# The last expert pass: rows of the other passes are summed into x before the last weight slot, and the pass's own result is gated from its bank

## The diff under test

The gathers are started at slot 1 of the last pass instead of slot 4. ACT scales `x` by ALPHA (slots 3 and 4) and weighs the first gathered rows (slots 5 and 6); DVE adds the second ones (slots 5 and 6); POOL multiplies the sum by the channel gates and adds it to `x`, one group after the other. TensorE brings this `x` into banks 0 to 3 by products with the identity, before the products of the last `w_down` slot. The result of the last pass isn't copied to `y_slot` by ACT: DVE multiplies it by the gates of either group out of banks 6 and 7, a half at a time, and `last_selT` is then applied to these gated rows on top of banks 0 to 3. Statistics and centring of the LayerNorm read the banks. 16 idle products of TensorE fall away.

```diff
@@ GpSimd @@
+            pool.wait_ge(gate_in[1], 16 * G * 2)
+            for g in range(G):
+                pool.wait_ge(rows_summed, g + 1)
+                then(pool.tensor_tensor(best_y[0][:, g, :], best_y[0][:, g, :], gate_bc[1][g], ALU.mult))
+                pool.wait_ge(x_scaled, g + 1)
+                pool.tensor_tensor(x[:, g, :], x[:, g, :], best_y[0][:, g, :], ALU.add).then_inc(rows_added, 1)
@@ ScalarE, one_pass @@
-                    if j == 7 and last:
-                        for g in range(G):
-                            act.wait_ge(y_in[0][g], 16)
-                            nc.scalar.activation(best_y[0][:, g, :], best_y[0][:, g, :], ACT.Copy, scale=rs[:, 3, g:g + 1])\
-                                .then_inc(y_gated, 1)
-                    if j == 8:
+                    if j in (5, 6) and last:
+                        g = j - 5
+                        act.wait_ge(y_in[0][g], 16)
+                        nc.scalar.activation(best_y[0][:, g, :], best_y[0][:, g, :], ACT.Copy, scale=rs[:, 3, g:g + 1])\
+                            .then_inc(y_gated, 1)
+                    if j == 8 and not last:
                         multiplied(act, q + j // SLOTS, j % SLOTS)
                         nc.scalar.activation(y_slot[:, COL:2 * COL], bank[7][:, :], ACT.Copy).then_inc(y_ok, 1)
-                    if j == 4 and last:
+                    if j == 1 and last:
                         act.sem_inc(rows_go, 1)
+                    if j in (3, 4) and last:
+                        g = j - 3
+                        act.wait_ge(x_ok, 4)
+                        nc.scalar.activation(x[:, g, :], x[:, g, :], ACT.Copy, scale=ALPHA).then_inc(x_scaled, 1)
@@ VectorE, one_pass, behind the w_lo of the next slot @@
+                    if j in (5, 6) and last:
+                        g = j - 5
+                        dve.wait_ge(y_in[1][g], 16)
+                        dve.wait_ge(y_gated, g + 1)
+                        V.scalar_tensor_tensor(out=best_y[0][:, g, :], in0=best_y[1][:, g, :], scalar=rs[:, 4, g:g + 1],
+                                               in1=best_y[0][:, g, :], op0=ALU.mult, op1=ALU.add).then_inc(rows_summed, 1)
+                    if j == 8 and last:
...
+                        for half in range(2):
+                            at = slice(half * COL, (half + 1) * COL)
+                            multiplied(dve, q + j // SLOTS, j % SLOTS, 2 * half + 1)
+                            for g in range(G):
+                                V.tensor_tensor(last_y[g][:, at], bank[6 + half][:, :], gate_bc[1][g][:, at], ALU.mult)\
+                                    .then_inc(last_gated, 1)
@@ VectorE, expert_residual_norm @@
                 for g in range(G):
                     for half in range(2):
                         dve.wait_ge(back_mm, 2 * g + half + 1)
-                        at = slice(half * COL, (half + 1) * COL)
-                        ins = V.tensor_tensor(gate_bc[n % 2][g][:, at], bank[2 * g + half][:, :], gate_bc[n % 2][g][:, at], ALU.mult)
+                        ins = V.bn_stats(st[:, g, half, :], bank[2 * g + half][:, :])
+                        if g == 1 and half == 0:
+                            inverse(0).then_inc(rstd_ok, 1)
                     then(ins)
-                    then(V.scalar_tensor_tensor(out=x[:, g, :], in0=x[:, g, :], scalar=ALPHA, in1=gate_bc[n % 2][g],
-                                                op0=ALU.mult, op1=ALU.add))
-                    statistics(g)
+                    V.bn_aggr(mv[:, g, :], st[:, g, :, :].rearrange("p a b -> p (a b)")).then_inc(stats_ok, 1)
...
+                for half in range(2):
+                    centred(0, half).then_inc(scaled_ok, 1)
...
+                centred(1, 0)
+                then(centred(1, 1))
+                then(inverse(1))
+                for half in range(2):
+                    V.scalar_tensor_tensor(out=x[:, 1, halves[half]], in0=x[:, 1, halves[half]], scalar=rstd[:, 1:2],
+                                           in1=beta[:, halves[half]], op0=ALU.mult, op1=ALU.add).then_inc(x_ok, 1)
@@ TensorE, one_pass, the three w_down slots @@
                     j = 2 * CHUNKS + d
+                    if d == CHUNKS - 1 and last:
+                        for g in range(G):
+                            pe.wait_ge(rows_added, g + 1)
+                            for half in range(2):
+                                pe.matmul(bank[2 * g + half][:, :], ident[:, :], x[:, g, half * COL:(half + 1) * COL],
+                                          start=True, stop=False)
                     pe.wait_ge(hT_ok, hc + (d + 1))
@@ TensorE, behind the last pass @@
                     for g in range(G):
-                        pe.wait_ge(rows_summed, g + 1)
                         for half in range(2):
-                            o = bank[2 * g + half][:, :]
-                            pe.matmul(o, ident[:, :], best_y[0][:, g, half * COL:(half + 1) * COL], start=True, stop=False)
-                            if g == 0:
-                                pe.wait_ge(y_ok, last_pass * 2 + (half + 1))
-                            pe.matmul(o, last_selT[:, g, :], y_slot[:, half * COL:(half + 1) * COL], start=False, stop=True)\
-                                .then_inc(back_mm, 1)
+                            pe.wait_ge(last_gated, 2 * half + g + 1)
+                            pe.matmul(bank[2 * g + half][:, :], last_selT[:, g, :], last_y[g][:, half * COL:(half + 1) * COL],
+                                      start=False, stop=True).then_inc(back_mm, 1)
...
-                    idle_products(16, 6)
```

More of the change, by code:

```diff
@@ L140, in program @@
         x_slot, y_slot = tokens[:, 0, :], tokens[:, 1, :]
+        last_y = [y_slot, h[:, 1, 0:2 * COL]]
         best_y = [flat[:, b * 1024:(b + 2) * 1024].rearrange("p (g d) -> p g d", g=G) for b in (B_Q, B_V)]
@@ L227, in program @@
             sem(n) for n in ("back_sel", "back_t", "back_ok", "rows_summed", "back_mm"))
+        x_scaled, rows_added, last_gated = sem("x_scaled"), sem("rows_added"), sem("last_gated")
         slot_mm, slot_ok = sem("slot_mm"), sem("slot_ok")
@@ L690, in one_pass @@
                         gathered(p + 1)
-                    if j == 8:
[L692 to L695, removed]
+                    if j == 8 and not last:
+                        act.wait_ge(y_sent, p * 16 + 16)
                         multiplied(act, q + j // SLOTS, j % SLOTS, 1)
@@ L1125, in one_pass @@
                         back_selected()
+                    if j in (5, 6) and last:
[5 more added lines that the diff above has]
+                    if j == 8 and last:
+                        dve.wait_ge(y_kept, 16)
+                        dve.wait_ge(gate_in[1], 16 * G * 2)
+                        for half in range(2):
[4 more added lines that the diff above has]
+                                    .then_inc(last_gated, 1)
                     if j in between:
@@ L1133, in one_pass, with expert_residual_norm, inverse, centred @@
                         V.tensor_tensor(hc, hc, bank[2 + c % 2][:, 0:n], ALU.mult).then_inc(h_ok, 1)
[L1135 to L1143, removed]
+            def expert_residual_norm():
+                gamma, beta = ln_gb[2 * DEPTH][:, 0, :], ln_gb[2 * DEPTH][:, 1, :]
+                halves = [slice(half * COL, (half + 1) * COL) for half in range(2)]
+                def inverse(g):
+                    dve.wait_ge(std_ok, G * 2 * DEPTH + g + 1)
+                    return V.reciprocal(rstd[:, g:g + 1], sd[:, g:g + 1])
+                def centred(g, half):
+                    return V.scalar_tensor_tensor(out=x[:, g, halves[half]], in0=bank[2 * g + half][:, :], scalar=mv[:, g, 0:1],
+                                                  in1=gamma[:, halves[half]], op0=ALU.subtract, op1=ALU.mult)
                 for g in range(G):
@@ L1146, in expert_residual_norm @@
                         dve.wait_ge(back_mm, 2 * g + half + 1)
-                        at = slice(half * COL, (half + 1) * COL)
-                        ins = V.tensor_tensor(gate_bc[n % 2][g][:, at], bank[2 * g + half][:, :], gate_bc[n % 2][g][:, at], ALU.mult)
+                        ins = V.bn_stats(st[:, g, half, :], bank[2 * g + half][:, :])
+                        if g == 1 and half == 0:
+                            inverse(0).then_inc(rstd_ok, 1)
                     then(ins)
-                    then(V.scalar_tensor_tensor(out=x[:, g, :], in0=x[:, g, :], scalar=ALPHA, in1=gate_bc[n % 2][g],
-                                                op0=ALU.mult, op1=ALU.add))
-                    statistics(g)
+                    V.bn_aggr(mv[:, g, :], st[:, g, :, :].rearrange("p a b -> p (a b)")).then_inc(stats_ok, 1)
                 dve.wait_ge(ld_ln, 32 * (2 * DEPTH + 1))
-                for g in range(G):
-                    dve.wait_ge(std_ok, G * (n + 1) + g + 1)
-                    ins = V.reciprocal(rstd[:, g:g + 1], sd[:, g:g + 1])
-                    if g == 0:
```

(10 more changed lines are left out.)

## What the kernel has to compute

```python
ALPHA = (2 * DEPTH) ** 0.25
...
def moe_swiglu(h, router, wg, wu, wd):
    probs = jax.nn.softmax((h @ router).astype(jnp.float32), axis=-1)
    top_v, top_i = lax.top_k(probs, TOP_K)
    top_v = top_v / jnp.sum(top_v, axis=-1, keepdims=True)
    gates = jnp.sum(jax.nn.one_hot(top_i, N_EXPERTS, dtype=jnp.float32) * top_v[..., None], axis=-2).astype(h.dtype)
    out = jnp.zeros_like(h)
    for e in range(N_EXPERTS):
        out = out + gates[..., e:e + 1] * swiglu(h, wg[e], wu[e], wd[e])
    return out
...
        xp = layer_norm(ALPHA * xp + mp[5] * f_p, ln2_g[l], ln2_b[l])
        xs = layer_norm(ALPHA * xs + ms[5] * f_s, ln2_g[l], ln2_b[l])
```

## Baseline

| what | value |
|---|---|
| timed runs, median (lowest to highest) | 1153.0 us (1151.08 to 1157.49) |
| profiled execution, span (the only time given for it) | 1149.7 us |
| TensorE busy | 1124.8 us, 98% |
| VectorE busy | 864.4 us, 75% |
| ScalarE busy | 690.2 us, 60% |
| GpSimd busy | 111.4 us, 10% |
| moved by DMA | 335.74 MB, mean 292 GB/s |
| chain that ended last | PE 86%, DVE 8%, DMA 4%, ACT 1%, issue 1% |
| granted TensorE clock | 1.000 |

### One profiled run, no edit

One profiled execution on the slowest core, in us unless ns is written; L12 is line 12 of the kernel. 1 busy time (PEld: TensorE's weight loads), 2 busy tenths in 40 slices (PEclk: granted clock), 3 DMA queues, 4 the chain that ended last, 5 costly groups with the idle time before them and its releaser, 6 DMA issues.

```text
span 1149.7 us, 15723 instructions
## 1 busy us (share of the span) xinstructions
PE 1124.8 (98%) x5581; PEld 895.6 (78%) x5581; DVE 864.4 (75%) x1229; ACT 690.2 (60%) x1010; POOL 111.4 (10%) x136
## 2 busy tenths in 40 slices
PE   5999999999999999999999999999999999999997
PEld 1667677888789889767777888888888888888884
DVE  1676657767776455688767776799999999899987
ACT  2544445644744344464555654678887887788873
POOL 5230100000061000040010000011011010000020
PEclk9999999999999999999999999999999999999999
DMA  9999886657759946497675466399999999999992
GB/s 351 363 374 378 299 320 245 204 184 255 272 155 408 330 157 206 162 329 270 218 237 194 168 222 217 122 340 363 384 387 385 386 391 384 389 385 387 390 386 82
DMA packets 167065, 335.74 MB, mean 292 GB/s; under 512 B 6704, under 2 KB 27296, under 8 KB 167008
## 3 DMA queue, kind: packets, MB, share of 16 engines
q1 hardware_dynamic: 158432, 307.25, 75.0%
q0 software_dynamic: 8544, 27.73, 6.9%
q10 hardware_dynamic: 32, 0.01, 0.0%
HBM read 317.63 MB, written 17.33 MB: 291 GB/s over the span
## 4 chain that ended last, share of the span: by engine, by line
PE 86%; DVE 8%; DMA 4%; ACT 1%; issue 1%; SPq 0%; DVEq 0%; ACTq 0%
PE bank L1423 25%; PE bank L1425 25%; PE bank L1424 25%; DVE w_lo L893 4%; PE bank L1640 2%; DMA raw<-in_ada_w 2%; PE bank L1706 1%; DMA raw<-in_moe_w_down 1%; DMA raw<-in_w_in 1%; PE bank L1724 1%; PE bank L1714 1%; PE bank L1582 1%; ACT w_hi L576 1%; PE bank L1649 1%; PE bank L1571 1%
## 5 line engine op out<-in xcount | busy, mean ns | idle before, releaser
L893 DVE TENSOR_TENSOR w_lo<-raw,w_hi 128x1024 fp32r<-128x1024 f32 (+1 forms) x504 | 590.8, 1197 | 174.5 <-ACT w_hi L576 169.8
L576 ACT ACTIVATE w_hi<-raw 128x1024 fp32r<-128x1024 f32 (+1 forms) x504 | 501.4, 1008 | 323.1 <-PE bank L1425 292.1
L1423 PE MATMUL bank<-w_hi,xT_hi 128*128 128x512 f32 (+1 forms) x1056 | 411.6, 390 | 2.9 <-DVE w_lo L893 2.1
L1425 PE MATMUL bank<-w_lo,xT_hi 128*128 128x512 f32 (+1 forms) x1056 | 401.9, 381 | 0.0
L1424 PE MATMUL bank<-w_hi,xT_lo 128*128 128x512 f32 (+1 forms) x1056 | 400.8, 380 | 0.0
L1423 PEld LDWEIGHTS bank<-w_hi,xT_hi 128*128 128x128 f32 x1056 | 199.4, 189 | 43.5 <-DVE w_lo L893 5.4
L1425 PEld LDWEIGHTS bank<-w_lo,xT_hi 128*128 128x128 f32 x1056 | 198.1, 188 | 35.4
L1424 PEld LDWEIGHTS bank<-w_hi,xT_lo 128*128 128x128 f32 x1056 | 198.7, 188 | 31.1
L1423 PE MATMUL bank<-w_hi,hT_hi 128*128 128x512 f32 x360 | 142.6, 396 | 2.0 <-DVE w_lo L893 1.8
L1425 PE MATMUL bank<-w_lo,hT_hi 128*128 128x512 f32 x360 | 140.6, 390 | 0.0
L1424 PE MATMUL bank<-w_hi,hT_lo 128*128 128x512 f32 x360 | 140.4, 390 | 0.0
(11 more groups left out here) (257 smaller groups left out, 837.5 us busy)
## 6 DMA issues: line engine op xcount, KB each, us to landing
raw<-in_w_in SPq DMA_DIRECT2D x52, 1024.0 KB, 7.0
raw<-in_ada_w SPq DMA_DIRECT2D x48, 1024.0 KB, 9.3
raw<-in_moe_w_gate SPq DMA_DIRECT2D x32, 1024.0 KB, 8.7
raw<-in_moe_w_up SPq DMA_DIRECT2D x32, 1024.0 KB, 9.6
raw<-in_moe_w_down SPq DMA_DIRECT2D x32, 1024.0 KB, 9.8
raw<-in_moe_w_gate SPq DMA_DIRECT2D x16, 768.0 KB, 11.4
raw<-in_moe_w_up SPq DMA_DIRECT2D x16, 768.0 KB, 10.4
raw<-in_moe_w_down SPq DMA_DIRECT2D x16, 768.0 KB, 10.2
```

What stands on the lines that cost most here:

```text
L576: nc.scalar.activation(w_hi[:, unit, 0:n], raw[:, r, at:at + n], ACT.Copy).then_inc(hi_done, 1)
L893: V.tensor_tensor(w_lo[:, unit, 0:n], raw[:, r, at:at + n], w_hi[:, unit, 0:n].bitcast(F32), ALU.subtract).then_inc(lo_done, 1)
L1423: pe.matmul(o, hi, wh, start=start, stop=False)
L1425: return pe.matmul(o, hi, wl, start=False, stop=stop)
```

## A guess before measuring

Weights were taken to bound the kernel where the change acts. A tail about 6 us shorter against a last slot 6.5 to 8.2 us later gave 0.5 to 2 us slower, taken as 2: 1155 us, range 1149 to 1161.

## Measured

The kernel now needs 0.54% more time.

| what | before | after |
|---|---|---|
| median of the timed runs (five each) | 1153.6 us (1151.08 to 1157.83) | 1159.89 us (1159.24 to 1163.18) |
| ratio after to before, 95% interval | | 1.0054 (1.004 to 1.0069) |
| profiled execution, time and span | span 1149.7 us | 1160.16 us, span 1158.4 us |
| VectorE busy | 864.4 us | 870.5 us |
| ScalarE busy | 690.2 us | 690.7 us |

The kernel became slower by 0.54%, some 6.2 us. The two profiled spans differ by 8.7 us, but 2.4 us of that are there ahead of all that was changed: one of ACT's copies to `w_hi` starts at 1092.79 before and at 1095.22 after, and the first gather, the earliest part of the change, is issued at 1096.22.

The account below looks back on a forecast made before the run.

Parts of the forecast that it names:

- The tail gets shorter by about 6 us: From the last slot's end to the kernel's end: 12.7 us instead of 18.75, a gain of about 6 us.
- TensorE waits for group 1's sum, made behind slot 7's rests: Ahead of the last slot: TensorE waits for this sum, which begins behind slot 7's rests in VectorE's order.
- Slot 7's second half lands at 1120 to 1121.6: Weights of the last pass: the earlier gathers take their share of a full DMA; before, the landing was at 1120.0.
- The other way that was named: Strongest way to the other side: slot 7 lands about 3 us earlier, POOL's passes are shorter, kernel about 1150 us.
- The sum of group 1's gathered rows is done at 1124.7 to 1126.3: On VectorE behind slot 7's rests: the sum takes 1.24 us and is done at 1124.7 to 1126.3.
- GpSimd needs two passes of 3.27 us: After group 1's sum, ahead of the last slot: two GpSimd passes of 3.27 us, until 1131.4 to 1133.
- Two identity products and the last slot follow: On TensorE: 1.7 us and 4.4 us, ending at 1137.5 to 1139.2, 6.5 to 8.2 us later than before.
- TensorE stands idle and may come back slower: Ahead of the last slot: idle for some 5 us; the reason for saying 2 us out of 0.5 to 2 slower.

## Looking back

### Why the prediction was right in direction and short in size

The forecast was 1155 us, 2 us slower, from a tail shorter by 6 us and a last slot later by 6.5 to 8.2. Measured: 1159.9 us, 6.2 us slower (ratio 1.0054, 1.004 to 1.0069). That is inside the range of 1149 to 1161 us, but only because the range was wide: the loss is three times the 2 us forecast, and at 0.54% it falls just into the class that was given 0.24 (slower by over 0.5%), not the one given 0.66 (within 0.5%).

The main cause of the measured outcome: GpSimd's four passes that multiply the gathered rows by the gates and add them to `x`, which TensorE needs ahead of the last weight slot. With these four passes alone left out, the changed kernel took 0.9975 (0.9962 to 0.9988) of the time before instead of 1.0054, 9.1 us less. They cost in two ways, by standing in the chain themselves and by holding VectorE, whose `w_lo` passes (they put the rests of the weights into `w_lo`) waited for them.

**The tail gets shorter by about 6 us.** Right: from the end of the last slot's products to the end of the run it was 18.75 us before and 12.1 after, 6.6 less, where 12.7 had been counted.

**TensorE waits for group 1's sum, made behind slot 7's rests.** Right as a mechanism: in the chain of waits after, TensorE's identity products start when GpSimd's second addition ends, at 1140.18.

**Slot 7's second half lands at 1120 to 1121.6, as the earlier gathers take their share of a full DMA before it.** Right within a microsecond: ScalarE began on it, after a wait for it, at 1124.43, which is 1122.0 on the clock of the trace before (the trace after is 2.4 us late ahead of all that was changed, and this is taken off). The other way that was named, a landing some 3 us earlier, did not come. With the earlier gathers alone in the kernel before, the time did not change (0.9997, 0.9983 to 1.001).

**The sum of group 1's gathered rows is done at 1124.7 to 1126.3.** This is the term that was mis-sized. It was done at 1134.4, or 1132.0 with the 2.4 us taken off, 5.7 to 7.3 us late. The forecast let VectorE's `w_lo` passes run at 1.2 us beside GpSimd's passes; two of them took 3.23 and 3.40. In the run with GpSimd's passes for group 0 left out, the four `w_lo` passes of slot 7 took 4.62 us instead of 8.82, and the kernel 3.7 us less (1.0022 against 1.0054), although nothing on TensorE's last wait had been taken away. With all four passes left out, the sum was done at 1130.3, or 1127.6 with the 2.7 us taken off by which that trace is late. So 4.4 us of the lateness went with GpSimd's passes, and 1.3 us beyond the forecast's range remained. In the traces those lie in slot 7's rests, which start later, behind the sums and scalings that ScalarE and VectorE now make in between; that part was read and not tried.

The trace of the kernel before had the hold already, some 800 us earlier, in rows that the forecast did not use. In the timelines of GpSimd and VectorE there, passes of the same lengths stand beside each other:

```profile
324.81 2.38 POOL L489 TENSOR_TENSOR x<-work 128x1024 f32<-128x1024 f32 x1 [51.74 <-DVE work L1010]
327.27 3.26 POOL L490 TENSOR_TENSOR x<-x,work 128x1024 f32<-128x1024 f32 x1
...
325.08 3.20 DVE L893 TENSOR_TENSOR w_lo<-raw,w_hi 128x1024 fp32r<-128x1024 f32 x1 [0.36 <-ACT w_hi L576]
...
328.20 3.41 DVE L893 TENSOR_TENSOR w_lo<-raw,w_hi 128x1024 fp32r<-128x1024 f32 x1
```

**GpSimd needs two passes of 3.27 us.** Nearly right: 2.39 and 3.21 us with a gap, 5.7 instead of 6.5. The 3.27 had the hold in it: a GpSimd pass of this size that started while VectorE stood idle, at 58.06 in the trace before, took 2.40, and the passes of the forecast's row stood beside a `w_lo` pass. With the two passes moved to VectorE at 1.23 us each, the kernel took 1.0011 (0.9994 to 1.0028), 5.0 us less than with GpSimd, even though VectorE had more to do.

**Two identity products and the last slot follow.** As counted: 2.0 and 4.1 us against 1.7 and 4.4. With group 1's identity products put behind the last slot, so that TensorE didn't wait there, the time stayed the same (1.0056, 1.0034 to 1.0077): the last slot's own rests, beside GpSimd, took 7.68 us instead of the 3.56 they take without it. So the wait in that place is not the whole price; the hold on VectorE stands right behind it.

**TensorE stands idle and may come back slower.** The clock did fall to 0.50, but in slot 7, and TensorE still had 1.04 us to wait for GpSimd afterwards. With the clock kept at 1.00 there by idle products, that wait grew to 3.10 us and the time did not get better (1.007, 1.0047 to 1.0094). The halved clock in slot 7 was not the price.

In sum, on the trace before's clock the last slot ended at 1143.9 instead of the forecast 1137.5 to 1139.2. The missing 4.7 to 6.4 us are the hold on VectorE (4.2 us in slot 7's passes) and the later start of these passes, less some 0.8 us by which GpSimd's two passes for group 1 were shorter than counted.

### What to carry to other kernels

Before work is handed to an idle GpSimd, look at what VectorE does at that time: if its instructions have two operands in SBUF, as the `w_lo` passes here, count GpSimd's passes as VectorE's own, and at GpSimd's length (2.4 us here for what VectorE does in 1.23). A sum that is taken off the tail must be ready where it is now waited for; follow the chain of every operand back in each engine's order, and let the last one be made by an engine that isn't held by the work ahead of it. Work that fills TensorE's idle time doesn't help where the wait it fills is on another engine.

### What the runs showed of the hardware

GpSimd and VectorE took turns, instruction by instruction: GpSimd's first pass took 2.37 us, and its second, queued behind a waiting `w_lo` pass, 3.24 us, of which about 0.9 are that pass. So a GpSimd duration in such rows holds waiting time as well. A VectorE instruction with one of its two operands in a bank was not held: in the timelines of the kernel before it ran in 0.55 us within a GpSimd pass, as it did at 1123.40 with GpSimd idle.

```profile
787.38 3.44 POOL L544 TENSOR_TENSOR x<-work 128x1024 f32<-128x1024 f32 x1 [34.40 <-PE bank L1571]
...
788.48 0.55 DVE L1116 TENSOR_TENSOR hT_lo<-bank,hT_hi 128x384 fp32r<-128x384 f32 x1
```

The granted clock of TensorE fell in this stretch of the changed kernel, and not in the profiled execution of the kernel before; other timed executions of the kernel before had means of 0.989 to 0.999, as the changed kernel had (0.988 to 0.996). By stretch of the changed kernel (window, its length, then the busy time of TensorE's products and weight loads, VectorE, ScalarE and GpSimd, the granted clock, DMA share, GB/s):

```profile
1124.00:1128.00 4.00, 1.74 (x10) 1.25 (x9) 4.00 (x3) 3.69 (x5) 3.80 (x2) 1.00 0.54 202
1128.00:1130.00 2.00, 1.75 (x6) 0.87 (x4) 2.00 (x1) 0.21 (x1) 1.82 (x1) 0.65 0.04 8
1130.00:1135.00 5.00, 4.04 (x10) 3.19 (x11) 5.00 (x6) 1.48 (x2) 0.55 (x1) 0.50 0.00 0
1135.00:1140.00 5.00, 4.14 (x14) 2.39 (x12) 5.00 (x2) 3.18 (x4) 4.92 (x2) 0.96 0.00 0
1140.00:1146.00 6.00, 5.82 (x22) 4.17 (x23) 3.70 (x5) 0.00 (x0) 0.13 (x1) 1.00 0.00 0
```

TensorE is busy for 1.74 of 4 us ahead of the fall, at 0.50 (1.2 GHz) between 1130 and 1135, with products of 0.63 us instead of 0.39, and back at 1.00 (2.4 GHz) by 1136, while it works through slot 7 without a wait.
